# A decoder layer on eight cores: sums of the conditioning product placed elsewhere, one w_in panel loaded later, and output products cut into other parts

## The chip, the cores and the metric

The kernel runs on all 8 cores of one Trainium2 chip, two dies of four cores (0 to 3, 4 to 7). The metric is the device time in microseconds (us) of the slowest core. Each core works alone: nothing passes between cores.

## The reference

One hybrid decoder layer over 1024 rows of 1024 numbers, fp32. Three sublayers follow each other, each with its own normalisation, and each modulated by shift, scale and gate that come from one conditioning vector:

```python
mods = silu(c) @ w_ada + b_ada            # 9 vectors: sh1 sc1 gt1 sh2 sc2 gt2 sh3 sc3 gt3
u = x * (1 + sc1) + sh1
x = LN(ALPHA * x + 0.5 * (1 + gt1) * ((silu(u @ w1) * (u @ w3)) @ w2))     # FFN1, 2816 wide
u = x * (1 + sc2) + sh2
z = u @ w_in + b_in                       # q 512, k 128, v 128, pool 512 columns
a = sliding_window_attention(rope(q), rope(k), v, sinks)   # window 128, 8 heads on 2 kv heads
m = (trailing means over 2, 4, 8, 16 rows - z_pool) @ w_pool * pool_scale
x = LN(ALPHA * x + (1 + gt2) * (concat(a, m) @ w_out + b_out))             # mixer
u = x * (1 + sc3) + sh3
x = LN(ALPHA * x + 0.5 * (1 + gt3) * ((silu(u @ w1) * (u @ w3)) @ w2))     # FFN2
```

## The kernel before

**Tiling.** A core owns one tile of 128 rows (OWN). The attention and the pool also need the 128 rows ahead of it (PREV), so each core computes FFN1 and part of w_in for both tiles, and the rest for OWN alone. FFN1 runs over 11 blocks of 256 hidden columns; for a block, `up` multiplies the modulated input by a 512-column panel of w1 and w3 (lines L445 to L447), ScalarE and VectorE form the gated product (L738, L931), TensorE transposes it (L471), and `down` multiplies by the block's rows of w2 (L484 to L486). Each pass of a block for one tile is a gating e, 0 to 21 in FFN1 and from E2 = 22 on in FFN2. Each of these matmuls is done as three products of high and low halves: ScalarE makes the high half of a weight (L722 for panels, L732 for w2), VectorE the low half (`low_part` L344, `w2_low` L927). Between FFN1 and FFN2 stands the mixer: the norm (`norm_stats`, `normalise`), the w_in panels ZA, ZB and ZC (q; k, v and pool), the rotation, scores, probabilities, pool products, and the out product (L620), which is one fp32 product without halves. `stay_busy` (L520) issues matmuls whose result nobody uses.

**The conditioning sums.** mods is not a matmul: each of 18 pieces of w_ada (2 MB) is multiplied by c and summed along its rows on VectorE, in 4 group sums per piece (`ada`, L949), and `ada_store` (L963) puts a finished piece away. Pieces 0 to 3 (shift and scale of FFN1) are early. The other 14 pieces, 56 group sums, are spread over VectorE's program by the table TAKE: `more(place)` stores what the place before completed and makes as many sums as TAKE says. The places are in program order ("A", block, 0 to 2) in the FFN1 blocks 2 to 8, ("T", 0 to 4) in the last two blocks and the norm after FFN1, ("B", 0 to 6) in the mixer, ("C", block, 0 to 1) in FFN2. ("T", 4) lies between `norm_stats(1)` and `normalise(1)` of the OWN tile; ("B", 0) lies ahead of the bias and rotation of q, ("B", 1) behind them, ("B", 2) between the softmax's row maximum and its denominator.

**The loads.** All large loads are issued on one queue, SP's, in the order of LOADS: a = piece of w_ada, w = FFN1 panel, z = w_in panel (z0 ZA, z1 ZB, z2 ZC), o = half of w_out, g = FFN2 panel, d = w2 block, l = the last two w2 blocks in one buffer. Loads other than d take one of 6 raw buffers. `assign` gives each load the buffer that by `given_back` comes free first, and SP waits, in program order, until that buffer's reader is done. The POOL queue carries small loads; b_in, window and w_pool are issued there after FFN1's last down product, and the first bias addition of the mixer (`z_store(0)`, L1132) waits for all three.

**Column parts.** PARTS says in which column parts and PSUM banks a sublayer's output product is made; `norm_stats` gates, adds and takes statistics part by part.

```python
TAKE = {... ("T", 0): 5, ("T", 1): 2, ("T", 4): 1, ("B", 0): 2, ("B", 1): 3, ("B", 2): 3, ...}
halves, parts = (slice(0, H), slice(H, D)), (slice(0, H), slice(H, H + 2 * P), slice(H + 2 * P, D))
```

The functions that the change touches, with the lines of the profile:

Of the kernel before, what the change touches and what calls it, by code (L numbers as in the profile page):

```python
# [62 lines left out]
def pieces_of(unit):  # L63
# [22 lines left out]
def completed(place):  # L86
# [11 lines left out]
    "d0 w2 d1 w3 a4 d2 w4 w5 d3 a5 w6 d4 a6 a7 d5 a8 a9 d6 w7 w8 d7 w9 a10 d8 w10 a11 d9 a12 "  # L98
    "a13 d10 z0 z1 z2 o0 a14 o1 a15 g0 g1 g2 g3 d11 g4 d12 g5 g6 d13 a16 d14 g7 d15 g8 d16 g9 d17 d18 "
# [67 lines left out]
def layer(nc, t, o_out):  # L167
# [43 lines left out]
    stats = at("stats", [P, 18], f32)  # L211
# [30 lines left out]
    with ctx:  # L242
# [41 lines left out]
        halves, parts = (slice(0, H), slice(H, D)), (slice(0, H), slice(H, H + 2 * P), slice(H + 2 * P, D))  # L284
        PARTS = [list(zip(cols, banks)) for cols, banks in ((halves, (0, 1)), (halves, (2, 3)), (parts, (4, 5, 1)), (parts, (2, 3, 0)))]
# [148 lines left out]
        def _(pe):  # L434
# [39 lines left out]
            def down(e):  # L474
# [132 lines left out]
            stay_busy(2, 2)  # L607
# [63 lines left out]
            out_product(PARTS[2][0], (4, 5, 6, 7), True, False)  # L671
# [7 lines left out]
            for part in PARTS[2][1:]:  # L679
                out_product(part, (4, 5, 6, 7), True, False)  # L680
# [32 lines left out]
        def _(act):  # L713
# [10 lines left out]
            def w2_high(v, j):  # L724
                if j == 0:
# [197 lines left out]
        def _(dve):  # L923
            def w2_low(v, j0, j1):
                for j in range(j0, j1):
                    dve.wait_ge(w2h_ok, 2 * v + j + 1)
                    dve.tensor_tensor(w2_lo_of(v)[:, j], w2_raw_of(v)[:, j], w2_hi[v % 2][:, j].bitcast(f32), ALU.subtract).then_inc(w2l_ok, 1)  # L927
# [397 lines left out]
```

## Time and profile before

| | us |
|---|---|
| median of 3 runs | 424.21 |
| the 3 runs | 416.78, 424.21, 424.57 |
| the profiled execution, its own time | 421.04 |
| its span on the slowest core, core 1 | 419.1 |
| spans of the 8 cores | 405.0 to 419.1 |
| TensorE, VectorE, ScalarE busy on core 1 | 385.1, 321.8, 201.6 |
| moved by the DMA engines | 120.06 MB, mean 286 GB/s |

The span runs from a core's first to its last instruction; the 1.9 us beside it are the launch and the end. Times in the rows below are us from the start of the span of the core that is named. The granted clock is TensorE's, as a share of full speed: 1.00 is 2.4 GHz and 0.50 is 1.2 GHz; 0.81 lies between.

### The profile page before, as it was taken

The page shows a single profiled execution, that of the slowest core. Times are in us where ns is not written, and L with a number is a line of the kernel's source. Part 1 is how long each engine was busy: PE and PEld are TensorE (multiplying, and loading weights), DVE is VectorE, ACT ScalarE, POOL GpSimd, SP SyncE. Part 2 cuts the span into 40 slices and gives each one's busy share as a digit, 9 for nine tenths or more (in the row PEclk, how much of TensorE's full clock was granted, in tenths as well). Part 3 has the DMA queues.
Part 4 walks back from the last instruction along what each step waited for, and adds up shares of the span by engine and source line. Part 5 has one row for each costly group of instructions (what it writes and reads, how often), then busy time and mean ns, then how long its engine had stood idle before and what let it go on. Part 6 is the DMA issues. An engine that isn't in the chain of part 4 may idle for free.

```text
span 419.1 us, 4529 instructions; the slowest of 8 cores (405.0 to 419.1 us)
## 1 busy us (share of the span) xinstructions
PE 385.1 (92%) x1664; PEld 302.7 (72%) x1664; DVE 321.8 (77%) x503; ACT 201.6 (48%) x312; POOL 7.0 (2%) x16
## 2 busy tenths in 40 slices
PE   3438999997999999999999999799899999999995
PEld 1316588885888888888888877647588888888881
DVE  0549767755579969797999979966878989887866
ACT  2123546424534356244436462666586577666430
POOL 0000000000000000000000200000000000000000
PEclk9986999999999999999999999999888888888885
DMA  7999999999997999999899995699997999499501
GB/s 214 316 321 319 326 338 314 307 317 306 332 328 259 302 319 345 327 336 299 299 279 350 321 312 213 202 308 329 350 349 242 311 335 332 153 302 304 199 0 50
DMA packets 14119, 120.06 MB, mean 286 GB/s; under 512 B 1489, under 2 KB 2513, under 8 KB 6034
## 3 DMA queue, kind: packets, MB, share of 16 engines
q1 hardware_dynamic: 13634, 118.33, 85.7%
q0 software_dynamic: 464, 1.45, 1.2%
q8 instruction: 13, 0.21, 0.2%
q14 instruction: 8, 0.07, 0.0%
HBM read 119.25 MB, written 0.52 MB: 286 GB/s over the span
## 4 chain that ended last, share of the span: by engine, by line
PE 76%; DMA 10%; DVE 9%; ACT 2%; issue 1%; SPq 1%; POOL 0%; DVEq 0%; ACTq 0%
PE ps L445 15%; PE ps L447 14%; PE ps L446 14%; PE ps L484 8%; PE ps L486 7%; PE ps L485 7%; DMA piece<-ada 5%; DVE piece L949 4%; PE ps L620 3%; DMA w_pool<-w_pool 3%; DMA w_raw<-down 2%; PE ps L471 2%; PE ps L709 1%; DVE low L344 1%; PE ps L643 1%
## 5 line engine op out<-in xcount | busy, mean ns | idle before, releaser
L445 PE MATMUL ps<-high,u_hi 128*128 128x512 f32 (+1 forms) x296 | 123.7, 418 | 9.5 <-DVE low L344 8.9
L344 DVE TENSOR_TENSOR low<-raw,high 128x1024 fp32r<-128x1024 f32 (+1 forms) x100 | 115.3, 1197 | 11.5 <-ACT high L722 11.4
L446 PE MATMUL ps<-low,u_hi 128*128 128x512 f32 (+1 forms) x296 | 119.7, 404 | 0.0
L447 PE MATMUL ps<-high,u_lo 128*128 128x512 f32 (+1 forms) x296 | 119.7, 404 | 0.0
L722 ACT ACTIVATE high<-raw 128x1024 fp32r<-128x1024 f32 (+1 forms) x100 | 97.5, 1035 | 3.6 <-DMA raw<-up 3.3
L949 DVE SCALAR_TENSOR_TENSOR piece<-piece,c_row 128x1024 f32<-128x1024 f32 x72 | 84.6, 1218 | 15.7 <-DMA piece<-ada 15.6
L445 PEld LDWEIGHTS ps<-high,u_hi 128*128 128x128 f32 x296 | 59.1, 200 | 23.8 <-DVE low L344 10.3
L447 PEld LDWEIGHTS ps<-high,u_lo 128*128 128x128 f32 x296 | 59.0, 199 | 12.5
L446 PEld LDWEIGHTS ps<-low,u_hi 128*128 128x128 f32 x296 | 59.1, 200 | 10.6 <-issue 0.2
L484 PE MATMUL ps<-w_hi,gt_hi 128*128 128x512 f32 (+1 forms) x154 | 58.3, 378 | 3.1 <-DVE gt_lo L936 3.1
L486 PE MATMUL ps<-w_hi,gt_lo 128*128 128x512 f32 (+1 forms) x154 | 57.8, 375 | 0.0
L732 ACT ACTIVATE w_hi<-w_raw 128x1024 fp32r<-128x1024 f32 x40 | 40.2, 1054 | 29.3 <-DMA w_raw<-down 29.3
L485 PE MATMUL ps<-w_lo,gt_hi 128*128 128x512 f32 (+1 forms) x142 | 53.5, 377 | 0.0
L927 DVE TENSOR_TENSOR w_lo<-w_raw,w_hi 128x1024 fp32r<-128x1024 f32 x40 | 47.1, 1218 | 5.2 <-ACT w_hi L732 5.2
L745 ACT ACTIVATE gt_hi<-ps 128x256 fp32r<-128x256 f32 x33 | 12.6, 382 | 71.2 <-PE ps L471 71.2
L936 DVE TENSOR_TENSOR gt_lo<-ps,gt_hi 128x256 fp32r<-128x256 f32 x33 | 13.9, 422 | 35.2 <-ACT gt_hi L745 35.1
L484 PEld LDWEIGHTS ps<-w_hi,gt_hi 128*128 128x128 f32 x154 | 31.1, 202 | 9.0 <-DVE gt_lo L936 3.8
L486 PEld LDWEIGHTS ps<-w_hi,gt_lo 128*128 128x128 f32 x154 | 31.0, 202 | 5.0
L485 PEld LDWEIGHTS ps<-w_lo,gt_hi 128*128 128x128 f32 x142 | 28.4, 200 | 4.9
L738 ACT ACTIVATE gated<-ps 128x256 f32<-128x256 f32 x33 | 12.5, 385 | 31.4 <-PE ps L447 31.4
L802 ACT ACTIVATE tmp<-ps,coef 128x256 f32<-128x256 f32 x8 | 4.5, 564 | 30.9 <-DVE coef L958 21.0
L931 DVE TENSOR_TENSOR gated<-gated,ps 128x256 f32<-128x256 f32 x33 | 13.5, 415 | 6.5 <-ACT gated L738 6.4
(117 smaller groups left out, 259.5 us busy)
## 6 DMA issues: line engine op xcount, KB each, us to landing
raw<-up SPq DMA_DIRECT2D x22, 2048.0 KB, 16.0
piece<-ada SPq DMA_DIRECT2D x17, 2048.0 KB, 15.0
w_raw<-down SPq DMA_DIRECT2D x20, 1024.0 KB, 8.3
raw<-w_in SPq DMA_DIRECT2D x2, 2048.0 KB, 17.3
raw<-w_out SPq DMA_DIRECT2D x2, 2048.0 KB, 14.5
piece<-ada SPq DMA_DIRECT2D x4, 512.0 KB, 31.6
piece<-down SPq DMA_DIRECT2D x2, 1024.0 KB, 12.7
h<-x_rows SPq DMA_DIRECT2D x2, 512.0 KB, 12.1
```

The costliest lines, as they stand in the source:

```text
L344: eng.tensor_tensor(low[s][:, k, 0:n], raw[s][:, k, 0:n], high[w % HIGH][:, k, 0:n].bitcast(f32), ALU.subtract).then_inc(low_ok, 1)
L445: pe.matmul(out, x_h, high[hs][:, k, 0:n], start=(k == 0), stop=False)
L446: pe.matmul(out, x_h, low[ls][:, k, 0:n], start=False, stop=False)
L447: mm = pe.matmul(out, x_l, high[hs][:, k, 0:n], start=False, stop=(k == last))
L484: pe.matmul(out, gt_hi[e % 2][:, j], w2_hi[s][:, j, cols], start=(i == 0 and j == 0), stop=False)
L485: pe.matmul(out, gt_hi[e % 2][:, j], w2_lo_of(v)[:, j, cols], start=False, stop=False)
L486: mm = pe.matmul(out, gt_lo[e % 2][:, j], w2_hi[s][:, j, cols], start=False, stop=(last and j == 1))
L722: act.activation(high[w % HIGH][:, k, 0:width_w], raw[SLOT[n]][:, k, 0:width_w], ACT.Copy).then_inc(high_ok, 1)
L732: act.activation(w2_hi[v % 2][:, j], w2_raw_of(v)[:, j], ACT.Copy).then_inc(w2h_ok, 1)
L927: dve.tensor_tensor(w2_lo_of(v)[:, j], w2_raw_of(v)[:, j], w2_hi[v % 2][:, j].bitcast(f32), ALU.subtract).then_inc(w2l_ok, 1)
L936: dve.tensor_tensor(gt_lo[e % 2][:, :, :], src, gt_hi[e % 2][:, :, :].bitcast(f32), ALU.subtract).then_inc(gl_ok, 1)
L949: dve.scalar_tensor_tensor(row, row, 1.0, c_row[:, :], ALU.mult, ALU.mult, accum_out=out).then_inc(ada_sum, 1)
```

## The change

The time table TAKE is new. Group sums per stage go from 32 (A), 8 (T), 8 (B), 8 (C) to 32, 12, 4, 8: four sums leave the mixer and go ahead of the norm's end. Within A, ("A", 5, 1) has 4 sums in place of 2. T0 has 4 in place of 5, T1 3 in place of 2, T3 1 in place of 0, T4 4 in place of 1; B0 has 0 in place of 2, B1 keeps 3, B2 has 1 in place of 3. In FFN2's last block, ("C", 10, 0) has 2 sums in place of 0, so the last piece is stored behind `gated_low` of that block. LOADS is new: piece 4 moves to the front, some pairs are exchanged, and the panel ZC (z2) is loaded behind piece 14 and the first half of w_out. The out product is made in four parts of 256 columns in place of 512, 256, 256, and FFN2's down product in 256, 256, 512 in place of 512, 256, 256. The high halves of the last two w2 blocks lie in a buffer of their own, and the last block's halves are made one gating earlier. `stay_busy(2, 2)` ahead of q's transposes is gone.

```diff
 TAKE = {
-    ("A", 2, 0): 4, ("A", 3, 1): 2, ("A", 4, 1): 2, ("A", 4, 2): 4, ("A", 5, 0): 1, ("A", 5, 1): 2, ("A", 5, 2): 2, ("A", 6, 0): 3, ("A", 6, 2): 3,
-    ("A", 7, 1): 2, ("A", 8, 0): 3, ("A", 8, 1): 1, ("A", 8, 2): 3, ("T", 0): 5, ("T", 1): 2, ("T", 4): 1, ("B", 0): 2, ("B", 1): 3,
-    ("B", 2): 3, ("C", 2, 0): 1, ("C", 2, 1): 1, ("C", 3, 1): 1, ("C", 4, 0): 1, ("C", 9, 0): 2, ("C", 9, 1): 2,
+    ("A", 2, 0): 2, ("A", 2, 2): 2, ("A", 3, 0): 1, ("A", 3, 1): 1, ("A", 3, 2): 1, ("A", 4, 0): 4, ("A", 4, 1): 1, ("A", 5, 0): 2, ("A", 5, 1): 4,
+    ("A", 5, 2): 1, ("A", 6, 1): 1, ("A", 6, 2): 2, ("A", 7, 2): 3, ("A", 8, 0): 2, ("A", 8, 1): 2, ("A", 8, 2): 3, ("T", 0): 4, ("T", 1): 3,
+    ("T", 3): 1, ("T", 4): 4, ("B", 1): 3, ("B", 2): 1, ("C", 2, 1): 2, ("C", 5, 1): 1, ("C", 8, 0): 1, ("C", 9, 1): 2, ("C", 10, 0): 2,
 }
...
 LOADS = (
-    "d0 w2 d1 w3 a4 d2 w4 w5 d3 a5 w6 d4 a6 a7 d5 a8 a9 d6 w7 w8 d7 w9 a10 d8 w10 a11 d9 a12 "
-    "a13 d10 z0 z1 z2 o0 a14 o1 a15 g0 g1 g2 g3 d11 g4 d12 g5 g6 d13 a16 d14 g7 d15 g8 d16 g9 d17 d18 "
+    "a4 d0 d1 w2 w3 d2 w4 w5 d3 a5 d4 a6 w6 d5 a7 a8 a9 d6 w7 w8 d7 w9 a10 d8 a11 w10 d9 a12 "
+    "a13 d10 z0 z1 a14 o0 z2 g0 a15 o1 g1 g2 g3 d11 g4 g5 d12 g6 d13 a16 d14 g7 d15 g8 d16 d17 g9 d18 "
     "g10 d19 l0 a17"
 )
...
-        halves, parts = (slice(0, H), slice(H, D)), (slice(0, H), slice(H, H + 2 * P), slice(H + 2 * P, D))
-        PARTS = [list(zip(cols, banks)) for cols, banks in ((halves, (0, 1)), (halves, (2, 3)), (parts, (4, 5, 1)), (parts, (2, 3, 0)))]
+        halves, quarters = [[slice(n * D // m, (n + 1) * D // m) for n in range(m)] for m in (2, 4)]
+        parts = (*quarters[:2], halves[1])
+        PARTS = [list(zip(cols, banks)) for cols, banks in ((halves, (0, 1)), (halves, (2, 3)), (quarters, (4, 5, 1, 0)), (parts, (2, 3, 0)))]
...
+        def w2_hi_of(v):
+            return last_high[:, 2 * LAST_W2.index(v):2 * LAST_W2.index(v) + 2] if v in LAST_W2 else w2_hi[v % 2]
...
             pe.wait_ge(kt_ok, 1)
-            stay_busy(2, 2)
             pe.wait_ge(rope_ok, 3)
...
-            out_product(PARTS[2][0], (4, 5, 6, 7), True, False)
+            for part in PARTS[2][:2]:
+                out_product(part, (4, 5, 6, 7), True, False)
             values(0)
...
             values(1)
-            for part in PARTS[2][1:]:
+            pe.wait_ge(gate_ok, 4)
+            for part in PARTS[2][2:]:
                 out_product(part, (4, 5, 6, 7), True, False)
...
-                w2_low(BLOCKS + i, 0, 2)
+                if i + 1 < BLOCKS:
+                    w2_low(BLOCKS + i, 0, 2)
...
                 gated_low(e)
                 if i + 2 < BLOCKS:
                     low_part(dve, G0 + i + 2, 0, 2)
+                elif i + 2 == BLOCKS:
+                    w2_low(BLOCKS + i + 1, 0, 2)
```

The first place is the end of the norm of the OWN tile on VectorE. In the names of all these rows a number tells buffers apart; L949 is a group sum (L962 in the changed kernel), L980 to L988 are coefficients, L1033 is `normalise(1)`, L344 the first low half of panel ZB. Before:

```order
L1023 BN_STATS stats<-h_74 128x6
L1025 BN_AGGR small<-stats 128x2
L1027 TENSOR_SCALAR small<-small 128x1
L949 SCALAR_TENSOR_TENSOR piece_60,mods<-piece_60,c_row 128x1024
L980 TENSOR_SCALAR keep<-vec 128x8
L986 TENSOR_TENSOR small<-mods,vec 128x8
L988 SCALAR_TENSOR_TENSOR keep<-vec,small 128x8
L1033 TENSOR_SCALAR h_74<-h_74,small 128x512 x2
L344 TENSOR_TENSOR low_62<-raw_50,high_68 128x1024
```

Now:

```order
L1036 BN_STATS stats<-h_75 128x6
L1038 BN_AGGR small<-stats 128x2
L1040 TENSOR_SCALAR small<-small 128x1
L976 SCALAR_TENSOR_TENSOR mods<-mods,vec 128x4
L962 SCALAR_TENSOR_TENSOR piece_59,mods<-piece_59,c_row 128x1024 x4
L993 TENSOR_SCALAR keep<-vec 128x8
L999 TENSOR_TENSOR small<-mods,vec 128x8
L1001 SCALAR_TENSOR_TENSOR keep<-vec,small 128x8
L1046 TENSOR_SCALAR h_75<-h_75,small 128x512 x2
L350 TENSOR_TENSOR low_64<-raw_52,high_68 128x1024
```

A store and four sums stand between the variance and the normalisation, where one sum stood.

The second place is SP's queue at the end of FFN1. The row with w_in 128x8x256 is ZC (z2); w_out rows are the halves of w_out, up rows panels of FFN2; the bracket names what the issue waits for. Before:

```order
L377 DMA raw_53<-w_in 128x8x256 [waits ada_sum]
L377 DMA raw_51<-w_out 128x4096 [waits up_done]
L377 DMA piece_58<-ada 128x4096 [waits up_done]
L377 DMA raw_54<-w_out 128x4096 [waits ada_sum]
L377 DMA piece_55<-ada 128x4096 [waits z_done]
L377 DMA raw_52<-up 128x4096 [waits ada_sum]
```

Now:

```order
L383 DMA piece_59<-ada 128x4096 [waits ada_sum]
L383 DMA raw_51<-w_out 128x4096 [waits up_done]
L383 DMA raw_49<-w_in 128x8x256 [waits up_done]
L383 DMA raw_54<-up 128x4096 [waits ada_sum]
L383 DMA piece_59<-ada 128x4096 [waits ada_sum]
L383 DMA raw_50<-w_out 128x4096 [waits z_done]
```

ZC moved behind piece 14 and half a w_out, into a buffer that FFN1's last up product frees, and the first FFN2 panel follows it.

The third place is the softmax of the first kv head on VectorE: L1155 takes the scores under the mask, L1157 is the row maximum, L1166 the denominator, L1170 the probabilities. Before:

```order
L949 SCALAR_TENSOR_TENSOR piece_55,mods<-piece_55,c_row 128x1024
L1132 TENSOR_TENSOR z_own<-ps,b_in 128x256
L1155 COPY_PREDICATED probs<-tables,ps 128x512
L1157 TENSOR_REDUCE small<-probs 128x4
L1159 SCALAR_TENSOR_TENSOR small<-small,sinks 128x4
L1162 TENSOR_TENSOR small<-small,sinks 128x4
L963 SCALAR_TENSOR_TENSOR mods<-mods,vec 128x4
L949 SCALAR_TENSOR_TENSOR piece_55,mods<-piece_55,c_row 128x1024 x3
L1166 TENSOR_TENSOR small<-small 128x4
L1168 RECIPROCAL small<-small 128x4
L1170 TENSOR_TENSOR probs<-probs,small 128x512
```

Now:

```order
L962 SCALAR_TENSOR_TENSOR piece_59,mods<-piece_59,c_row 128x1024 x3
L1145 TENSOR_TENSOR z_own<-ps,b_in 128x256
L1168 COPY_PREDICATED probs<-tables,ps 128x512
L1170 TENSOR_REDUCE small<-probs 128x4
L1172 SCALAR_TENSOR_TENSOR small<-small,sinks 128x4
L1175 TENSOR_TENSOR small<-small,sinks 128x4
L962 SCALAR_TENSOR_TENSOR piece_59,mods<-piece_59,c_row 128x1024
L1179 TENSOR_TENSOR small<-small 128x4
L1181 RECIPROCAL small<-small 128x4
L1183 TENSOR_TENSOR probs<-probs,small 128x512
```

One sum and no store stand ahead of the denominator, where a store and three sums stood.

## Rows read from the trace of the kernel before

**Rows 1.** Spans and granted clock of the slowest core and of core 2.

```profile
core 1: 419.1 us, clock 0.924
core 2: 410.7 us, clock 0.973
```

**Rows 2.** Core 1 in stretches: busy time (instructions), granted clock, DMA share, GB/s.

```profile
280.00:290.00 10.00, 9.73 (x32) 5.92 (x33) 5.83 (x9) 8.72 (x10) 0.00 (x0) 1.00 1.01 338
290.00:300.00 10.00, 8.73 (x31) 5.52 (x30) 8.22 (x20) 2.69 (x8) 0.55 (x1) 0.81 1.00 331
```

**Rows 3.** The same view for 310 to 350 us, core 1 and core 2.

```profile
310.00:350.00 40.00, 40.00 (x182) 34.29 (x181) 36.03 (x41) 27.62 (x36) 0.00 (x0) 0.81 0.90 303
310.00:350.00 40.00, 38.22 (x192) 31.19 (x191) 38.20 (x44) 29.39 (x39) 0.00 (x0) 1.00 0.97 336
```

**Rows 4.** ScalarE, timeline: start, duration, ..., [idle before, what ended it].

```profile
96.14 2.00 ACT L732 ACTIVATE w_hi<-w_raw 128x1024 fp32r<-128x1024 f32 x2 [9.31 <-DMA w_raw<-down]
```

**Rows 5.** Block 5, timeline: VectorE's gated product, TensorE's transposes.

```profile
142.66 0.42 DVE L931 TENSOR_TENSOR gated<-gated,ps 128x256 f32<-128x256 f32 x1 [0.48 <-ACT gated L738]
144.77 0.38 PE L471 MATMUL ps<-tables,gated 128*128 128x128 f32 x2
```

**Rows 6.** End of the norm of OWN on VectorE, timeline.

```profile
240.13 1.22 DVE L949 SCALAR_TENSOR_TENSOR piece<-piece,c_row 128x1024 f32<-128x1024 f32 x1
241.81 1.00 DVE L1033 TENSOR_SCALAR h<-h,small 128x512 f32<-128x512 f32 x2
```

**Rows 7.** TensorE in that stretch: ZC for PREV, then the norm's transposes.

```profile
238.78 3.61 PE L590 MATMUL ps<-raw,tmp 128*128 128x256 f32 x16
242.51 1.06 PE L505 MATMUL ps<-tables,h 128*128 128x128 f32 x8
```

**Rows 8.** DMA issues at 213.5, 227.8 and 236.2: KB, us to landing.

```profile
raw<-w_in SPq DMA_DIRECT2D x1, 1024.0 KB, 15.8
piece<-ada SPq DMA_DIRECT2D x1, 2048.0 KB, 14.7
w_pool<-w_pool POOLq DMA_DIRECT2D x1, 256.0 KB, 13.0
```

**Rows 9.** VectorE's first bias addition of the mixer, timeline.

```profile
249.32 0.69 DVE L1132 TENSOR_TENSOR z_prev<-ps,b_in 128x512 f32<-128x512 f32 x1 [2.37 <-DMA w_pool<-w_pool]
```

**Rows 10.** Core 1 near the span's start, columns as in Rows 2.

```profile
30.00:32.00 2.00, 0.00 (x0) 0.00 (x0) 0.17 (x1) 2.00 (x4) 0.00 (x0) 0.50 1.02 344
```

**Rows 11.** TensorE in the mixer, timeline.

```profile
254.18 0.50 PE L445 MATMUL ps<-high,u_hi 128*128 128x512 f32 x1 [0.48 <-DVE low L344]
259.90 1.88 PE L520 MATMUL ps<-tables 128*128 128x512 f32 x4
261.62 0.64 PE L610 MATMUL ps<-tables,z_own 128*128 128x128 f32 x4
272.38 0.63 PE L635 MATMUL ps<-tables,probs 128*128 128x128 f32 x4 [1.60 <-DVE probs L1170]
```

**Rows 12.** VectorE in the mixer, timeline.

```profile
257.66 1.21 DVE L949 SCALAR_TENSOR_TENSOR piece<-piece,c_row 128x1024 f32<-128x1024 f32 x1
259.95 0.68 DVE L1132 TENSOR_TENSOR z_own<-ps,b_in 128x512 f32<-128x512 f32 x1
271.14 0.15 DVE L1166 TENSOR_TENSOR small<-small 128x4 f32<-128x4 f32 x1
```

**Rows 13.** ScalarE, last step of the first softmax's exponentials, timeline.

```profile
269.83 0.19 ACT L880 ACTIVATE small<-small 128x4 f32<-128x4 f32 x1
```

**Rows 14.** VectorE at the end of FFN2, timeline.

```profile
402.36 2.36 DVE L927 TENSOR_TENSOR last_low<-piece,w_hi 128x1024 fp32r<-128x1024 f32 x2 [0.53 <-ACT w_hi L732]
404.64 0.15 DVE L963 SCALAR_TENSOR_TENSOR mods<-mods,vec 128x4 f32<-128x4 f32 x1
```

**Rows 15.** TensorE at the end, timeline.

```profile
404.23 1.37 PE L498 MATMUL ps<-tables,mods 128*128 128x128 f32 x8
408.73 5.57 PE L709 MATMUL ps<-piece,ones 1*128 1x512 f32 x8
```

More of the change, by code:

```diff
@@ L186, in layer @@
     last_low = at("last_low", [P, GROUPS, D], f32r, raw_at + SLOT[PLACE["last", 0]] * KC * H * 4)
+    high_at = cur[0]
     high = [at(f"high{s}", [P, KC, H], f32r) for s in range(HIGH)]
+    last_high = at("last_high", [P, GROUPS, D], f32r, high_at + (PANELS - 2) % HIGH * KC * H * 4)
     mixed = at("mixed", [P, KC, P], f32, cur[0])
@@ L210, in layer @@
     sinks = at("sinks", [P, 2 * NH], f32)
-    stats = at("stats", [P, 18], f32)
+    stats = at("stats", [P, 24], f32)
     small = at("small", [P, 8 + 2 * 28 + KC], f32)
@@ L325, in used @@
             kind, x = STREAM[n]
-            return {"w": panel_used(x), "wo": (part_done, PARTS_BEFORE[2] + 1 + 2 * x), "ada": (ada_sum, GROUPS * (x + 1))}[kind]
+            return {"w": panel_used(x), "wo": (part_done, PARTS_BEFORE[2] + 2 + 2 * x), "ada": (ada_sum, GROUPS * (x + 1))}[kind]
         def landed(eng, n, q):
@@ L483, in down @@
                     for j in range(2):
-                        pe.matmul(out, gt_hi[e % 2][:, j], w2_hi[s][:, j, cols], start=(i == 0 and j == 0), stop=False)
+                        pe.matmul(out, gt_hi[e % 2][:, j], w2_hi_of(v)[:, j, cols], start=(i == 0 and j == 0), stop=False)
                         pe.matmul(out, gt_hi[e % 2][:, j], w2_lo_of(v)[:, j, cols], start=False, stop=False)
-                        mm = pe.matmul(out, gt_lo[e % 2][:, j], w2_hi[s][:, j, cols], start=False, stop=(last and j == 1))
+                        mm = pe.matmul(out, gt_lo[e % 2][:, j], w2_hi_of(v)[:, j, cols], start=False, stop=(last and j == 1))
                     if last:
@@ L729, in w2_high @@
                         act.wait_ge(w2_in[v % 2], 16 * (v // 2 + 1))
-                    if v >= 2:
+                    if v in LAST_W2:
+                        act.wait_ge(*panel_used(PANELS - 2))
+                    elif v >= 2:
                         act.wait_ge(*w2_used(v - 2))
-                act.activation(w2_hi[v % 2][:, j], w2_raw_of(v)[:, j], ACT.Copy).then_inc(w2h_ok, 1)
+                act.activation(w2_hi_of(v)[:, j], w2_raw_of(v)[:, j], ACT.Copy).then_inc(w2h_ok, 1)
             def silu(e):
@@ L908, in _ @@
                 silu(e)
-                for j in range(2):
-                    w2_high(BLOCKS + i, j)
+                if i + 1 < BLOCKS:
+                    for j in range(2):
+                        w2_high(BLOCKS + i, j)
                 if i + 2 < BLOCKS:
@@ L917, in _ @@
                     high_part(G0 + i + 2, 2, 4)
+                elif i + 2 == BLOCKS:
+                    for j in range(2):
+                        w2_high(BLOCKS + i + 1, j)
             for half in range(2):
@@ L1217, in _ @@
                 gate_product(e)
-                w2_low(BLOCKS + i, 0, 2)
+                if i + 1 < BLOCKS:
+                    w2_low(BLOCKS + i, 0, 2)
                 if i + 2 < BLOCKS:
@@ L1224, in _ @@
                     low_part(dve, G0 + i + 2, 2, 4)
+                elif i + 2 == BLOCKS:
+                    w2_low(BLOCKS + i + 1, 0, 2)
                 more("C", i, 1)
```

2 lines of the change are left out of this document (1 added, 1 removed).

## The prediction

> **What bounds the kernel now.** I read the spans first. Core 1 is the slowest at 419.1 us; core 2, with the same program, needs 410.7 us [rows 1]. The granted clock explains that: on core 1 it is 1.00 at 280 to 290 us and 0.81 at 290 to 300 us [rows 2], during the fp32 out product. In 310 to 350 us TensorE of core 1 is busy for all 40.00 us at 0.81 and starts 182 matmuls, core 2 starts 192 at 1.00 and is then also held by VectorE, busy 38.20 us [rows 3]. So FFN2 is bound by TensorE on the core that sets the time, and what earlier FFN2 panels would give lies in cover there. In FFN1, TensorE is busy throughout from about 99 us on; ahead of that it waits for w2 block 3, whose high halves start at 96.14 us after ScalarE's wait of 9.31 us for a DMA [rows 4]. That wait ends with the bytes ahead of it in the queue, and the same bytes are ahead of it in both orders. What is left where VectorE sets the pace is the norm after FFN1, the mixer, and the last gating. The time must move there.
>
> **Front: LOADS.** Piece 4 comes forward and pushes two FFN1 panels back by 2 MB. The gap that it may open is closed by the wait for w2 block 3, which ends at the same byte count. I take 0, with a bound of +1 us.
>
> **Block 5: four sums in ("A", 5, 1).** A sum costs 1.145 us: two of them fill 257.66 to 259.95 us [rows 12]. The gated product behind this place starts at 142.66 us after a wait of 0.48 us for ScalarE, takes 0.42 us, and TensorE transposes its result at 144.77 us [rows 5]. The slack is 144.77 - 143.08 = 1.69 us, and with the 0.48 us that VectorE waited 2.17 us. Two more sums are 2.29 us, and the extra sum of ("A", 5, 0) ahead of them pushes VectorE by about 0.5 us more. That leaves 2.29 + 0.5 - 2.17 = 0.6 us on TensorE, which has no other work there. The other places of A stay under counts that the table before already had at like places; cost 0, bound +1.
>
> **End of the norm.** T0 and T1 exchange a sum, which is 0 in all. T3 gains one and T4 three, 4 x 1.145 = 4.6 us, and a store of 0.15 us. VectorE works without a gap from FFN1's last down product to the normalisation that starts at 241.81 us [rows 6], so these 4.7 us delay the normalisation in full, to 246.5 us. TensorE multiplies ZC for PREV until 238.78 + 3.61 = 242.39 us and starts the norm's transposes at 242.51 us [rows 7], without idle between. So they start at about 247.2 us: +4.7 us. The sums of T4 need piece 14; it takes ZC's old issue at about 213.5 us, which landed in 15.8 us with 1 MB [rows 8], and the second MB adds some 3 us, so it is there at about 233 us.
>
> **ZC later.** Before, ZC's panel was issued at about 213.5 us and landed 15.8 us later, at 229.3 us. Now it waits for FFN1's last up product, at about 227.85 us, behind half a w_out. Before, piece 14 was issued at that time and landed 14.7 us later, at 242.5 us [rows 8], when the same megabytes had been moved. So I put ZC at 242.5 us: TensorE, done with up at 238.78, then idles for 3.7 us, and ZC for PREV ends at 242.5 + 3.6 = 246.1 us, still ahead of the 247.2 us at which the normalised rows arrive. Cost 0 beside the late norm. Its bounds: if it lands by 238.8 us nothing at all, and if it lands when w_pool did, see the rivals. What hides it is the norm's own delay.
>
> **q.** The first bias addition of the mixer ended a wait of 2.37 us for w_pool [rows 9], so VectorE is behind its old time by only 4.7 - 2.37 us there, and the 0.48 us (0.6 with the pipeline's refill) that TensorE waited for a low half at 254.18 us [rows 11] go: -0.6. Before, q's bias addition came at 259.95 us behind two sums [rows 12], and q's transposes at 261.62 us behind 1.88 us of `stay_busy` [rows 11]. Without the two sums the rotation is done some 2.3 us earlier, ahead of the last w_in product, which ends at 259.90; then the transposes follow the product directly, 1.7 us earlier. In all at q: +4.7 - 0.6 - 1.7 = +2.4 us. B1's sums need piece 15, which now waits for piece 14's last sum at about 246 us; with 15 us to land it is there at 261, and the first of these sums comes at about 263.5 us, so I take 0.
>
> **Probabilities.** The exponentials ended at 269.83 + 0.19 = 270.02 us [rows 13], and the denominator came at 271.14 [rows 12], behind three sums, so the sums were the later by 1.1 us. With one sum the exponentials are the later: -1.1. TensorE's transposes of the probabilities had waited 1.60 us for VectorE at 272.38 us [rows 11], so they feel it in full: they come 2.4 - 1.1 = +1.3 us late.
>
> **Out product and FFN2.** Four parts issue the same columns, and the last part has 256 columns as before, so the norm behind it starts as before: 0. FFN2's other order of parts makes the last part 512 wide, and the statistics about 0.7 us longer; they end under the rows product that TensorE runs from 408.73 us for 5.57 us [rows 15], so 0. The last block's low halves, 2.36 us at 402.36 us [rows 14], are exchanged with two sums of 2.29 us: 0. The store of the last piece came at 404.64 us [rows 14], while TensorE was spreading the gate (404.23, 1.37 us [rows 15]); behind `gated_low` it comes at about 405.1, and half of the spread and the down product behind it move by +0.6 us. Bounds of this paragraph: -0.5 to +1.
>
> **Sum.** 0.6 + 1.3 + 0.6 = +2.5 us against the profiled execution's own 421.04 us (span 419.1 and 1.9 us around it): 423.5 us. That execution lies 3.2 us under the median of the runs shown, 424.21 us; the same shift on the median gives 426.7 us. I predict 426 us. About 2% (8.5 us) is what a measurement of this kernel tells from no change, so the likeliest verdict is none, on the slower side.
>
> **Rivals.**
>
> *ZC lands with w_pool (slower).* w_pool's 256 KB, issued on POOL's queue at about 236.2 us, took 13.0 us [rows 8], to 249.2 us: the small loads and SP's queue slowed each other in just this stretch. If ZC is caught there, behind FFN2's first panel too, it lands at about 249 us, ZC for PREV ends at 252.8 us, and the norm's transposes start at 252.9, +10.4 us in place of +4.7. That is 5.7 us more. TensorE would also have stood for 10 us: near the start of the span, where it had done nothing for some us, the clock is 0.50 [rows 10], and ZC's 3.61 us [rows 7] at half clock cost up to 3.6 us more; I take 2.5. In all 426.7 + 5.7 + 2.5 = 435 us, slower by 2.5%. For it: one small load did take 13 us there. Against it: ZC is ahead of the panel in SP's queue, and the piece issued at its new time landed at 242.5. It decides from a landing at about 243.7 us. The Trainium skill, "DMA: Bandwidth & Descriptors", section "Issuing engines are not separate DMA queues", says that DMAs started by different engines run on the same 16 DMA engines and interleave; w_pool's 13.0 us for 256 KB agrees, and by it ZC would be slowed by b_in, window and w_pool in its turn, 1.4 MB in all. Those were in the queues before as well, and are in the 14.7 us that I used. Chance 0.12.
>
> *A higher clock in FFN2 (faster).* If the slowest core stayed at 1.00 as core 2 does, it would gain what separates the two, 8.4 us [rows 1]: 426.7 - 8.4 = 418 us, and from the profiled execution 423.5 - 8.4 = 415, which is 2% under the median. For it: the fall comes in the out product, whose parts change, and two of eight cores are spared. Against it: all work behind it is the same matmuls, and the slowest of six cores would have to change. Chance 0.10.
>
> *The sums at T are hidden, those of B count in full.* If VectorE had room at T that the timeline doesn't show, as with VectorE's wait of 2.37 us [rows 9] in the mixer, the norm costs 2.3 us in place of 4.7, q comes at 0 and the probabilities at -1.1: 426.7 - 2.4 = 424.3, or 422 where block 5 and the tail cost nothing. No change. Chance 0.13.
>
> *The change doesn't do what it says.* FFN2's panels come earlier into the hole of the queue, yet TensorE is busy without a gap there [rows 3], so nothing of it shows. This is part of the forecast.
>
> **How the numbers follow.** The forecast (424 to 429 us) has 0.55, the hidden sums 0.13, ZC's late landing 0.12, the higher clock 0.10; 0.10 are left for what I don't see, spread on both sides. The range goes from the higher clock's 416 us to 432 us, which leaves out the worst part of ZC's case and some of the unseen. Faster by over 2% (under 415.7): 0.10. Slower by over 2% (over 432.7): 0.11. The rest, 0.79, is within 2%.
>
> **What would show it.** In the trace of the changed kernel: ZC landing at about 242.5 us and TensorE idle before ZC for PREV by 3 to 4 us; the norm's transposes 4 to 6 us later than 242.51; q's transposes only 2 to 3.5 us later than 261.62 with no `stay_busy` ahead; the denominator directly behind the exponentials; the probability transposes 1 to 2.5 us later than 272.38; the rows product some 2.5 us later than 408.73. The prediction is wrong if ZC lands behind 244 us, if TensorE's clock falls to 0.50 in its new idle, if piece 15 is late for B1, or if fewer or more cores run FFN2 at 0.81.

## The result, and the profile after

The changed kernel took 425.2 us (median of 6 runs), the kernel before 417.89 us beside it (median of 6 runs: the three of the section on the time before, and 416.65, 417.54 and 418.24 us); the ratio is 1.0186, with a 95% interval of 1.0149 to 1.0224. It is slower by 1.9%, just inside the 2% that a measurement here can tell. In every series some executions ran with a lowered clock on part of the chip; the ratios leave them out, and where too few others are left (the first and the last series below), times stand without a ratio and no verdict is drawn from them.

The profiled execution took 424.96 us, against 421.04. The spans of the first three cores, with the mean granted clock (for [rows 1]):

```profile
core 0: 421.9 us, clock 0.965
core 1: 416.1 us, clock 0.971
core 2: 423.0 us, clock 0.963
```

Core 2 is now the slowest, 12.3 us longer than before; core 1 is 3 us shorter, at a higher mean clock. Core 1 follows, since the rows of before are its rows. TensorE at the end of FFN1 and in the mixer, timeline (for [rows 7, 11]):

```profile
245.66 6.72 PE L596 MATMUL ps<-raw,tmp 128*128 128x256 f32 x16 [8.68 <-DMA raw<-w_in]
252.22 1.04 PE L511 MATMUL ps<-tables,h 128*128 128x128 f32 x8
268.76 0.60 PE L615 MATMUL ps<-tables,z_own 128*128 128x128 f32 x4
...
278.39 0.63 PE L640 MATMUL ps<-tables,probs 128*128 128x128 f32 x4 [0.54 <-DVE probs L1183]
```

ZC for PREV, which ran without idle ahead of it, now waits 8.68 us for its panel, and then needs 6.72 us in place of 3.61. The same stretches as windows: busy time, and at the end of a row the granted clock, DMA share and GB/s:

```profile
236.00:240.00 4.00, 0.98 (x5) 0.48 (x3) 3.83 (x9) 0.00 (x0) 0.53 (x1) 1.00 1.02 293
240.00:245.00 5.00, 0.00 (x0) 0.00 (x0) 4.96 (x13) 0.00 (x0) 1.04 (x1) 0.65 1.00 291
245.00:250.00 5.00, 4.34 (x10) 3.53 (x11) 1.45 (x2) 0.00 (x0) 0.00 (x0) 0.50 0.94 340
250.00:255.00 5.00, 5.00 (x23) 3.86 (x22) 1.15 (x4) 2.06 (x6) 0.00 (x0) 0.82 0.99 341
```

TensorE stands from 237 to 245.7 us, its clock falls to 0.50, and the product runs at that clock. VectorE was done before: its normalisation started at 244.32 us.

```profile
244.32 1.00 DVE L1046 TENSOR_SCALAR h<-h,small 128x512 f32<-128x512 f32 x2
```

The loads, issues of 218 to 232 us and of 232 to 240 us (for [rows 8]): KB, us to landing.

```profile
raw<-w_in SPq DMA_DIRECT2D x1, 1024.0 KB, 19.7
...
raw<-up SPq DMA_DIRECT2D x1, 2048.0 KB, 17.0
b_in<-b_in POOLq DMA_DIRECT2D x1, 640.0 KB, 11.2
window<-window POOLq DMA_DIRECT2D x1, 512.0 KB, 16.6
w_pool<-w_pool POOLq DMA_DIRECT2D x1, 256.0 KB, 22.3
```

ZC's megabyte took 19.7 us in place of 15.8, w_pool's 256 KB 22.3 in place of 13.0. FFN2 on core 1 (for [rows 3]) shows the other side:

```profile
310.00:350.00 40.00, 39.93 (x207) 33.23 (x206) 35.35 (x40) 30.42 (x39) 0.00 (x0) 1.00 0.98 306
```

207 matmuls in place of 182, at a clock of 1.00. That holds on all eight cores of this execution. The end, VectorE and then TensorE (for [rows 14, 15]):

```profile
398.61 1.22 DVE L962 SCALAR_TENSOR_TENSOR piece<-piece,c_row 128x1024 f32<-128x1024 f32 x1
...
400.90 0.42 DVE L944 TENSOR_TENSOR gated<-gated,ps 128x256 f32<-128x256 f32 x1
401.23 1.22 DVE L962 SCALAR_TENSOR_TENSOR piece<-piece,c_row 128x1024 f32<-128x1024 f32 x1
...
403.86 0.16 DVE L976 SCALAR_TENSOR_TENSOR mods<-mods,vec 128x4 f32<-128x4 f32 x1
```

```profile
401.37 0.44 PE L477 MATMUL ps<-tables,gated 128*128 128x128 f32 x2 [0.88 <-DVE gated L944]
401.64 0.60 PE L504 MATMUL ps<-tables,mods 128*128 128x128 f32 x4
404.07 0.65 PE L504 MATMUL ps<-tables,mods 128*128 128x128 f32 x4 [1.82 <-DVE mods L976]
407.47 3.69 PE L716 MATMUL ps<-piece,ones 1*128 1x512 f32 x8
```

TensorE waits twice in the last gating: 0.88 us for the gated product, which stands behind the last low halves and two sums, and 1.82 us for the store behind two more. Before, core 1 at a clock of 0.81 had no such wait; core 3, at the higher clock, waited for the store alone:

```profile
392.32 0.65 PE L498 MATMUL ps<-tables,mods 128*128 128x128 f32 x4 [0.78 <-DVE mods L963]
```

For all cores I divided each profiled execution at the same instructions and took the median of the eight cores (us). The points are the start of the norm's transposes of PREV and of OWN, of q's and of the probabilities' transposes, the start of FFN2's first up product, the end of its last one, and the start of the rows product.

| kernel | PREV | to OWN | to q | to prob. | to FFN2 | FFN2 | to rows |
|---|---|---|---|---|---|---|---|
| before | 229.1 | 11.8 | 18.3 | 10.7 | 26.8 | 101.3 | 8.3 |
| changed | 231.1 | 22.9 | 16.5 | 9.7 | 26.3 | 92.2 | 10.3 |
| difference | +2.0 | +11.1 | -1.8 | -1.0 | -0.5 | -9.1 | +2.0 |

The sum is +2.7 us, near the 3.9 us between the two profiled executions, and less than the 7.3 us between the medians of the runs. It is the small remainder of two large terms of opposite sign.

### The profile page after: what moved, and what is told of

It reads as the page before. It is cut to its first block, busy times and chain, and to the rows that moved or that the text cites. A ratio compares the mean times of both kernels' runs of the same rounds, so it can differ in the third digit from the quotient of the medians.

```text
span 423.0 us, 4559 instructions; the slowest of 8 cores (414.5 to 423.0 us)
## 1 busy us (share of the span) xinstructions
PE 371.9 (88%) x1676; PEld 292.1 (69%) x1676; DVE 321.1 (76%) x506; ACT 201.4 (48%) x312; POOL 7.1 (2%) x16
## 4 chain that ended last, share of the span: by engine, by line
PE 65%; DMA 21%; DVE 6%; SPq 4%; issue 2%; ACT 2%; POOL 0%; ACTq 0%; DVEq 0%
PE ps L451 12%; PE ps L453 12%; PE ps L452 12%; DMA raw<-up 9%; PE ps L490 6%; PE ps L491 6%; PE ps L492 6%; DMA w_raw<-down 5%; DMA raw<-w_in 5%; PE ps L625 3%; SPq L391 3%; DMA piece<-ada 2%; DVE piece L962 2%; PE ps L596 1%; PE ps L477 1%
## 5 line engine op out<-in xcount | busy, mean ns | idle before, releaser
L451 PE MATMUL ps<-high,u_hi 128*128 128x512 f32 (+1 forms) x296 | 119.4, 403 | 13.2 <-DVE low L350 11.4
L453 PE MATMUL ps<-high,u_lo 128*128 128x512 f32 (+1 forms) x296 | 115.6, 390 | 0.0
L452 PE MATMUL ps<-low,u_hi 128*128 128x512 f32 (+1 forms) x296 | 115.5, 390 | 0.0
L962 DVE SCALAR_TENSOR_TENSOR piece<-piece,c_row 128x1024 f32<-128x1024 f32 x72 | 84.8, 1220 | 15.4 <-DMA piece<-ada 15.4
L451 PEld LDWEIGHTS ps<-high,u_hi 128*128 128x128 f32 x296 | 56.0, 189 | 28.6 <-DVE low L350 12.2
L453 PEld LDWEIGHTS ps<-high,u_lo 128*128 128x128 f32 x296 | 56.0, 189 | 12.1
L490 PE MATMUL ps<-w_hi,gt_hi 128*128 128x512 f32 (+1 forms) x142 | 53.0, 373 | 5.7 <-issue 3.3
L940 DVE TENSOR_TENSOR w_lo<-w_raw,w_hi 128x1024 fp32r<-128x1024 f32 x40 | 47.1, 1219 | 11.3 <-ACT w_hi L741 11.3
L492 PE MATMUL ps<-w_hi,gt_lo 128*128 128x512 f32 (+1 forms) x142 | 52.0, 366 | 0.0
L490 PEld LDWEIGHTS ps<-w_hi,gt_hi 128*128 128x128 f32 x142 | 26.7, 188 | 13.0 <-issue 5.7
L949 DVE TENSOR_TENSOR gt_lo<-ps,gt_hi 128x256 fp32r<-128x256 f32 x33 | 13.9, 422 | 22.9 <-ACT gt_hi L754 22.9
L492 PEld LDWEIGHTS ps<-w_hi,gt_lo 128*128 128x128 f32 x142 | 26.7, 188 | 4.9
L765 ACT ACTIVATE tmp<-ps,coef 128x128 f32<-128x128 f32 x24 | 8.7, 468 | 25.4 <-PE ps L511 25.3
```

The source lines that it names most:

```text
L451: pe.matmul(out, x_h, high[hs][:, k, 0:n], start=(k == 0), stop=False)
L452: pe.matmul(out, x_h, low[ls][:, k, 0:n], start=False, stop=False)
L453: mm = pe.matmul(out, x_l, high[hs][:, k, 0:n], start=False, stop=(k == last))
L490: pe.matmul(out, gt_hi[e % 2][:, j], w2_hi_of(v)[:, j, cols], start=(i == 0 and j == 0), stop=False)
L492: mm = pe.matmul(out, gt_lo[e % 2][:, j], w2_hi_of(v)[:, j, cols], start=False, stop=(last and j == 1))
L949: dve.tensor_tensor(gt_lo[e % 2][:, :, :], src, gt_hi[e % 2][:, :, :].bitcast(f32), ALU.subtract).then_inc(gl_ok, 1)
```

## The experiments

They came in three series, each on one chip; every kernel stands beside the kernel before on that chip.

**First series.** On this chip TensorE was granted about 0.9 throughout FFN1 and FFN2 (0.91, 0.96, 0.91 at 100 to 150, 150 to 200 and 200 to 230 us on core 2 of the first run), so FFN1 ended some 8 us later (transposes of PREV at 237 to 239 us, median of the cores). The kernel before took 427.73 us (median).

ZC's panel ahead of the first half of w_out:

```diff
-    "a13 d10 z0 z1 a14 o0 z2 g0 a15 o1 ...
+    "a13 d10 z0 z1 a14 z2 o0 g0 a15 o1 ...
```

> The changed kernel with one edit in LOADS: ZC's panel goes ahead of the first half of w_out again, into the raw buffer that this half had (z0 z1 a14 z2 o0). Theory 1, ZC's late landing is the loss: ZC lands at about 238 to 240 us on the slowest core, ZC for PREV runs at full clock right behind FFN1's last product (start 241, not 250), and the norm's transposes start when VectorE has normalised, at about 249.7 us in place of 256.1; 6 us less than the changed kernel, about 419 us, ratio to the kernel before about 1.004. Theory 2, the sums put ahead of the norm are the loss: the norm is what ends last and ZC only hides in it, at most 2 us are won, 423 us, ratio 1.014.

435.11 us. ZC ran directly behind FFN1 on all cores, and the norm's transposes then waited some 4.3 us (3.8 to 4.6) for VectorE's normalisation: 16.3 us from PREV to OWN. So with ZC in time the sums appear. But ZC was early on this chip in other runs too, so the two causes were not yet apart.

The kernel before with the changed kernel's order of loads there:

```diff
-    "a13 d10 z0 z1 z2 o0 a14 o1 a15 g0 g1 ...
+    "a13 d10 z0 z1 a14 o0 z2 g0 a15 o1 g1 ...
```

> The kernel before with one edit in LOADS: the stretch z0 z1 z2 o0 a14 o1 a15 g0 becomes the changed kernel's z0 z1 a14 o0 z2 g0 a15 o1. All sums stay where they were. Theory 1: ZC lands at about 248 to 250 us beside the small loads of the POOL queue, TensorE stands for 8 to 9 us, ZC for PREV runs at half clock (6.3 us in place of 3.6), the norm's transposes come at about 255 in place of 243 us: 10 to 12 us more than the kernel before, ratio about 1.025. Theory 2: without the moved sums most of the loss is not there: ratio under 1.008.

427.78 us. Only core 0 waited for ZC by more than 0.7 us:

```profile
245.69 6.49 PE L590 MATMUL ps<-raw,tmp 128*128 128x256 f32 x16 [3.72 <-DMA raw<-w_in]
```

There the wait was 3.72 us and the product ran at the low clock, 6.49 us. On the other cores ZC landed 9.4 to 12.0 us after its issue, where the changed kernel's first profile had 19.2 to 20.9 us on its eight cores, and it was there in time. FFN1's last up product releases ZC's issue, so a later end of FFN1 moves issue and need together; what differs is how long ZC takes. The late place alone is therefore not a loss. When it becomes one, the landings of the next run show.

The small loads held until ZC has landed:

```diff
             power(0)
             pool.wait_ge(*w2_used(BLOCKS - 1))
+            power(1)
+            landed(pool, PLACE["w", ZC], 0)
             rows(b_in[:, :], "b_in", mix_in)
...
-            power(1)
             power(2)
```

> The changed kernel, with b_in, window and w_pool issued on the POOL queue only when ZC has landed (POOL's step for the norm goes ahead of them). Theory 1a, the small loads take ZC's share of the DMA engines: ZC's megabyte needs 3 to 4 us behind the half of w_out that lands at 241.2, so it lands at 244 to 246 us in place of 249.9 and the norm's transposes start at about 250 to 252 in place of 256.1; the small loads then land at about 254 to 258 and may hold the first bias addition; 2 to 5 us less than the changed kernel, ratio to the kernel before 1.007 to 1.014. Theory 1b, ZC is late by its place in SP's queue and its packets of 1 KB alone: it lands at 249 us or later as before, and the small loads come later still, so the kernel is no faster than the changed one, ratio 1.018 or more.

435.68 us. ZC was there ahead of TensorE on six cores (the others waited 1.0 and 1.8 us), as without the edit, so the time decides nothing. The landings do. Counted from the landing of the half of w_out ahead of it, ZC's megabyte needed 2.7 to 3.2 us here, with no small load on its way, and 8.0 to 9.0 us on the eight cores of the changed kernel's first profile. The next run, on the same chip, has the small loads where the changed kernel has them. On its core 1 they were issued 3.0 us ahead of the landing of the half of w_out, and ZC needed 7.6 us. On the seven others they were issued at most 1.7 us ahead of it, and ZC needed 2.6 to 2.9 us. On core 0 of the run before, 2.2 us ahead, it needed 5.3 us. In the first profile it was 3.0 to 4.8 us ahead on every core. Issue to landing on core 3 here, then on core 1 of the next run:

```profile
raw<-w_out SPq DMA_DIRECT2D x1, 2048.0 KB, 18.3
...
raw<-w_in SPq DMA_DIRECT2D x1, 1024.0 KB, 12.8
```

```profile
raw<-w_out SPq DMA_DIRECT2D x1, 2048.0 KB, 18.8
...
raw<-w_in SPq DMA_DIRECT2D x1, 1024.0 KB, 17.9
```

This speaks for theory 1a: the small loads take ZC's share where they go out well ahead of that landing. ZC's place and its packets alone (theory 1b) cost it nothing here.

Stage C as before:

```diff
-    ("T", 3): 1, ("T", 4): 4, ("B", 1): 3, ("B", 2): 1, ("C", 2, 1): 2, ("C", 5, 1): 1, ("C", 8, 0): 1, ("C", 9, 1): 2, ("C", 10, 0): 2,
+    ("T", 3): 1, ("T", 4): 4, ("B", 1): 3, ("B", 2): 1, ("C", 2, 0): 1, ("C", 2, 1): 1, ("C", 3, 1): 1, ("C", 4, 0): 1, ("C", 9, 0): 2, ("C", 9, 1): 2,
```

> The changed kernel with the kernel before's entries of stage C in TAKE (1, 1, 1, 1, 2, 2 in blocks 2, 2, 3, 4, 9, 9), so no sum stands in FFN2's last block. Theory A: the two sums in block 10 and the store behind them hold the last gated product and the gate's spread, and cost 2 us up to the rows product and up to 1 us in it by the lower clock behind the idle: 2 to 3 us less than the changed kernel, ratio to the kernel before about 1.012. Theory B, the prediction's term: only the store is late, 0.6 us: ratio 1.017.

432.68 us. The trace is that of theory A. The rows product follows the last up product by 8.5 us (median of the cores) where the two other kernels with the changed stage C had 11.6 and 11.5. On core 3 the store no longer holds anything: the gate is spread in one go, and only the gated product still waits.

```profile
407.61 0.44 PE L477 MATMUL ps<-tables,gated 128*128 128x128 f32 x2 [1.05 <-DVE gated L944]
407.88 1.04 PE L504 MATMUL ps<-tables,mods 128*128 128x128 f32 x8
```

**Second series.** TensorE at 1.00 in FFN1, as in the first profiles. The kernel before took 420.6 us (median of five runs). First the changed kernel again, without an edit.

> The changed kernel without an edit, beside the next three. If TensorE reaches FFN1's end early (clock 1.00 throughout FFN1), ZC lands some 8 us behind it, as in its first profile: ratio 1.018. If TensorE is slower in FFN1, as in the four runs before, ZC's landing is hidden and the ratio is made by the sums ahead of the norm (4 us) and the last block (2 to 3 us): again 1.014 to 1.020, with the time in other places.

426.79 us, ratio 1.0191 (1.004 to 1.0341). ZC was waited for by 7.5 to 9.2 us over the eight cores; the stages are those of the table within 0.8 us.

The sums of T and B as before:

```diff
-    ("T", 0): 4, ("T", 1): 3, ("T", 3): 1, ("T", 4): 4, ("B", 1): 3, ("B", 2): 1,
+    ("T", 0): 5, ("T", 1): 2, ("T", 4): 1, ("B", 0): 2, ("B", 1): 3, ("B", 2): 3,
```

> The changed kernel with the kernel before's entries of stages T and B in TAKE (T0 5, T1 2, T4 1, B0 2, B1 3, B2 3), so four sums fewer stand ahead of the norm and two again ahead of q. Theory of the sums: where ZC lands in time, the norm's transposes come 4 to 5 us earlier, the mixer gives back 2 to 3 of them (q behind two sums, denominator behind three): 1.5 to 3 us less than the changed kernel. Theory of ZC: where ZC lands last, the norm's transposes stay where they are (the sums were hidden in that wait) and the two sums ahead of q cost 1 to 2 us: no gain, or slower by up to 2 us.

430.9 us, ratio 1.031 (1.0147 to 1.0473): its shortest run, 428.8 us, is longer than the longest of the changed kernel on this chip, 427.8. TensorE on core 2, the slowest:

```profile
250.45 6.46 PE L596 MATMUL ps<-raw,tmp 128*128 128x256 f32 x16 [8.90 <-DMA raw<-w_in]
...
274.93 0.63 PE L615 MATMUL ps<-tables,z_own 128*128 128x128 f32 x4 [1.48 <-DVE z_own L1161]
```

The wait for ZC is unchanged, so the four sums were free there; behind q they cost again 1.7 us, and 1.2 us ahead of the probabilities (medians 18.2 and 10.8 us in place of 16.5 and 9.6). On cores 2 to 4 the stage to the probabilities took 13 us; on core 2 the granted clock was 0.69 at 275 to 279 us and 0.57 at 279 to 284 us there, where the run without an edit had 1.00. This is the theory of ZC.

ZC early and stage C as before, both edits at once:

> The changed kernel with two edits at once: ZC's panel ahead of the first half of w_out, and the kernel before's entries of stage C. If both costs are real and separate: ZC never ends the wait ahead of its product, the rows product follows the last up product by about 8.5 us in place of 10 to 12; what is left is the sums ahead of the norm, 2 to 4 us. Ratio to the kernel before 1.005 to 1.010, where the changed kernel has 1.018. If the loss were spread elsewhere (front, block 5), the ratio stays above 1.012.

424.9 and 425.1 us, ratio 1.0159 (0.9922 to 1.0395), too wide to tell it from 1.018. The trace tells what happened. TensorE on core 7, then VectorE:

```profile
243.52 3.61 PE L596 MATMUL ps<-raw,tmp 128*128 128x256 f32 x16
251.68 1.94 PE L511 MATMUL ps<-tables,h 128*128 128x128 f32 x8 [4.54 <-DVE h L1046]
266.66 0.80 PE L451 MATMUL ps<-high,u_hi 128*128 128x512 f32 x1 [4.29 <-DVE low L350]
```

```profile
264.16 0.69 DVE L1145 TENSOR_TENSOR z_prev<-ps,b_in 128x512 f32<-128x512 f32 x1 [7.59 <-DMA w_pool<-w_pool]
```

ZC's wait went, the sums appeared behind it (4.54 us), and then w_pool: VectorE waits 7.59 us for it, TensorE stands behind VectorE. From OWN's transposes to q's it is 24.4 us in place of 16.5. A wait was exchanged for another. w_pool had 256 KB and came last while half a w_out, the first FFN2 panel and piece 15 were on their way; the hold of the third series, which keeps the panel and what follows it back, takes this wait away. The last block did not do as expected: the rows product followed the last up product by 10.1 us in the median (8.7 to 11.3), not 8.5. The store's wait was gone on all cores, but the gated product, behind the low halves that are now made one gating earlier, waited 1.1 to 1.8 us.

The kernel before with the mixer's part of the change:

```diff
-            stay_busy(2, 2)
             pe.wait_ge(rope_ok, 3)
...
-    ... ("T", 4): 1, ("B", 0): 2, ("B", 1): 3, ("B", 2): 3,
+    ... ("T", 4): 1, ("B", 1): 3, ("B", 2): 2, ("B", 3): 3,
```

> The kernel before, with the part of the change that the trace shows as a gain and none of its cost: no stay_busy ahead of q's transposes, and the eight sums of stage B at B1 3, B2 2, B3 3 in place of B0 2, B1 3, B2 3; T and C and LOADS as before. If the sums ahead of q and of the denominator held TensorE: q's transposes come 1.7 us earlier, the probabilities' 2.5, the three sums at B3 give back about 1 us at the second mask: 1.5 us less than the kernel before, ratio 0.996. If the mixer's end is set elsewhere (the loads of w_out, the clock after idle): ratio 1.000.

419.71 us, ratio 1.0036 (0.9972 to 1.01): no difference that can be told. The mixer did get shorter, 16.6 + 9.6 + 27.7 = 53.9 us in place of 55.8, but FFN2 ran at 0.81 on six of eight cores here as in the first profile of the kernel before, and 1.9 us is less than the runs scatter.

**Third series.** The kernel before had one run to compare with, 419.1 us; the changed kernel without an edit did not run on this chip.

The changed kernel with SP's queue held ahead of the first FFN2 panel:

```diff
             def load(n):
                 kind, x = STREAM[n]
+                if (kind, x) == ("w", G0):
+                    sp.wait_ge(mix_in, 48)
```

> The changed kernel with one wait added: SP's queue holds the first FFN2 panel (g0, and what stands behind it) until b_in, window and w_pool have landed. ZC keeps its late place. Theory, too many bytes at once: between FFN1's last up product and the mixer's first bias addition ZC, the small loads and g0 share the DMA engines; without g0, w_pool lands at 248 to 250 us in place of 260, ZC at 246 to 248 in place of 250 to 252, and the norm's transposes come 2 to 4 us earlier than in the changed kernel: ratio to the kernel before 1.010 to 1.015. Rival, ZC's packets or its place alone: ZC lands where it did, ratio 1.019.

421.2 and 422.0 us. ZC's wait was 7.3 us in the median of the cores (5.3 to 8.4), in place of 8.4 in the first profile: 1.1 us less, where 2 to 4 were expected. TensorE on core 2:

```profile
246.61 6.47 PE L598 MATMUL ps<-raw,tmp 128*128 128x256 f32 x16 [7.04 <-DMA raw<-w_in]
```

So the panel behind ZC takes a small part of its time. Counted from the landing of the half of w_out, ZC still needed 6.2 to 8.3 us, and in that stretch only the small loads were on their way beside it. The stage to OWN was 21.5 us, by half a microsecond to one and a half shorter than without the hold.

The same hold, and ZC ahead of the half of w_out:

> The changed kernel with ZC's panel ahead of the first half of w_out and the same wait ahead of g0. Theory: ZC's wait is gone, and the wait for w_pool that took its place (7.6 us where ZC alone was moved) is gone too; what is left ahead of the mixer is the sums, 4 to 5 us of idle on TensorE ahead of the norm's transposes, of which the mixer gives back 2 to 3. Five to six us less than the changed kernel, ratio 1.005 to 1.009. Rival, the sums are the whole loss: ratio 1.016 or more.

420.5, 421.0 and 423.3 us. Now both loads are in time, and the sums are what is left, on core 2:

```profile
244.27 1.94 PE L513 MATMUL ps<-tables,h 128*128 128x128 f32 x8 [4.55 <-DVE h L1048]
```

To OWN 16.3 us, to q 18.6: 11.8 + 4.5 and 24.4 - 5.8. The hold removed the wait for w_pool, the sums cost 4.5 us. Behind their idle the granted clock was 0.50 at 244.3 to 246.2 us and 0.59 up to 248 us on core 2, which goes with the 2 us that the stage to q has above 16.5.

The same with stage C as before:

> The kernel of the run before with the kernel before's entries of stage C as well. The rows product follows the last up product by 8.5 us in place of 10 to 12: 2 to 3 us less again, ratio 0.998 to 1.003. If the last block cost only the 0.6 us of the prediction, 1.004 to 1.008.

417.1 and 419.3 us. To rows 10.2 us in the median, 8.6 to 11.2 over the cores, not the 8.5 us expected: as where both edits were made without the hold, the gated product still waits, by up to 1.8 us.

Last, the changed kernel's front, stage A and parts, with the loads from z0 to g1, stage C and T as before, and stage B as in the mixer's kernel above:

```diff
-    "a13 d10 z0 z1 a14 o0 z2 g0 a15 o1 g1 ...
+    "a13 d10 z0 z1 z2 o0 a14 o1 a15 g0 g1 ...
```

> The changed kernel's parts, front and stage A, with the kernel before's loads from z0 to g1, its stage C and its T sums, and the eight sums of stage B at B1 3, B2 2, B3 3. No ZC wait, no w_pool wait beyond 2 us, no late norm, no late last block: the mixer 1.5 to 2 us shorter than in the kernel before. If the three costs named are all there is, ratio 0.994 to 1.000; if the front, block 5 or the four parts cost something of their own, 1.002 to 1.006.

416.2 to 422.0 us (three runs), the kernel before 419.1 in one: no gain and no loss can be told. Its stages up to the probabilities, 11.8, 16.6 and 9.6 us, are as short as in any kernel here; PREV's transposes come at 232.1 us. But the wait for w_pool, expected to stay within 2 us, was 3.43, 4.92 and 7.55 us on cores 1, 3 and 6, and core 6 is the slowest; VectorE there:

```profile
256.69 0.69 DVE L1145 TENSOR_TENSOR z_prev<-ps,b_in 128x512 f32<-128x512 f32 x1 [7.55 <-DMA w_pool<-w_pool]
```

No kernel here was shown to beat the kernel before.

## Why the prediction was right, and where it was not

The verdict (within 2%, on the slower side) and the time (426 us, measured 425.2) hold, but not by the sum that led to them.

- **The step that failed is "ZC later", taken at 0.** It said that ZC lands when the same megabytes had landed before, at 242.5 us, and is covered by the late norm. On core 1 it landed 19.7 us after its issue at about 226 us, TensorE waited 8.68 us, and the half clock behind the idle cost 3.1 us more (6.72 in place of 3.61). What went wrong: the megabytes were the same, but not their order beside the small loads. Before, on core 1, the half of w_out landed 0.5 us behind the issue of the first small load, and piece 14 landed (242.5 us) ahead of b_in (244.0). Now it landed 3.4 us behind that issue, b_in landed at 244.4 us, and ZC at 245.6. ZC needed 9.0 us behind the half of w_out here; in the first series it needed 7.6 us on the core where the small loads were out 3.0 us ahead, and 2.7 to 3.2 us where they were held, so they took the time. It was the first rival, given 0.12, and nearly its numbers: +10.4 us and 2.5 for the clock forecast, +11.1 us in all measured at OWN's transposes over the cores. The DMA rule of the Trainium skill that was weighed there ("DMA: Bandwidth & Descriptors", section "Issuing engines are not separate DMA queues": transfers from different engines interleave on the same DMA engines) spoke for that rival, and the wait for w_pool that came when ZC moved ahead agrees with it.
- **The sums ahead of the norm: right in size, not in place.** 4.7 us forecast; 16.3 - 11.8 = 4.5 us where nothing else waits. In the changed kernel they are hidden in ZC's wait, as the run with the sums put back showed.
- **q and the probabilities: right.** From OWN's transposes to q's -2.3 us forecast, -1.8 measured; to the probabilities -1.1 and -1.0. The denominator now stands directly behind the exponentials. The run with these sums put back costs 1.7 and 1.2 us.
- **FFN2: a rival came true.** The higher clock (0.10) was there on all cores: -9.1 us between the two profiles. With it ZC's rival did not reach 435 us. But it is not the change's alone. In the second series the shortest run of the kernel before, 416.09 us, has a mean clock of 0.967 to 0.985 on its eight cores; a core that ran FFN2 at 0.81 has 0.92 to 0.93. Against that run the changed kernel (425.4 to 427.8 us, 0.959 to 0.980) is 9.3 to 11.8 us longer, about the table's sum without FFN2, +11.8 us. So that run, of which there is no trace, very likely kept the higher clock too.
- **The last gating: mis-sized.** +0.6 us forecast, +2.0 measured. The exchange of the last low halves against two sums was taken at 0 since the row was read at a clock of 0.81, where TensorE came late; at 1.00 the gated product is late by 0.88 us, and the store's wait is 1.82 us where core 3 of before had 0.78. Where the clock fell behind these waits (0.50 at 410 to 413 us on core 0) it was 2.1 to 3.5 us (11.8 on cores 0 and 2, in place of 8.3 and 9.7). The sums are not all of it: with stage C as before and the higher clock in FFN2 the stage still took 10.1 and 10.2 us, and the gated product waited behind the low halves.
- **Front and block 5: somewhat low.** +0.6 us with bounds to +2.6; +2.0 in the median, from -2.0 to +5.7 over the cores. Block 5 shows a wait of 0.26 us. In the front TensorE has a new wait of 0.2 to 2.0 us at 69 to 74 us for the low half of a panel, which the wait for w2 block 3 was to close.
- **Four parts: right**, 0 forecast, -0.5 us measured.

So the time was right by luck, twice. Between the two profiles the +2.5 us came near the +3.9 measured because an unseen loss of 6 to 7 us beyond the norm and a gain of 9 us in FFN2, to which the prediction gave 0.10, cancelled. And the 426 us stand on a median of 424.21 us, of which two of three runs were near 424; with three more runs, 416.65 to 418.24, it is 417.89. By the medians of the runs the change costs 7.3 us, three times the +2.5 forecast. What sets FFN2's clock stays open: the fastest runs of before have no profile, and no run here switches the clock by itself.

## What to carry to other kernels

When a load moves later, list everything that every queue has on its way in that stretch and bound the landing by the slowest of these rows, not by a count of megabytes on one queue; what decided here was whether the small loads went out some 3 us ahead of the landing of the load in front. A landing that misses costs the wait and the lower clock behind it. When several delays lie over each other, taking the last one away shows the next (here ZC, then w_pool, then the sums), so each has to be priced by a run in which the others are gone. Work that is put into the last block has nothing behind it to hide in.

## What the runs showed of the hardware

The granted clock in FFN2 differs between pairs of neighbouring cores. In the profiled execution of the kernel before, cores 2 and 3 kept 1.00 and 0.97 at 320 to 385 us and the six others had 0.81; in the mixer's kernel cores 4 and 5 kept 0.97. FFN2 took 101.3 us on a core at 0.81 and 91.4 to 93.4 at the higher clock. The Trainium skill, "TensorE: Matmul & The Clock Gate", Part 1, has the limit at 13/16 for a whole die; here two cores of a die stayed out of it, so the measurement decides. In the six kernels of the second and third series in which TensorE stood 4 us or more ahead of the mixer, FFN2 took 91.7 to 92.9 us in the median. Of the two others the mixer's kernel had 101.3, and the last kernel 96.2 us at a granted clock of 0.95 to 1.00 on all cores. So the higher clock came without such a pause too; what causes it was not tested. After such a pause the clock was 0.50: on core 2 of the kernel with ZC ahead and the hold the norm's transposes took 1.94 us behind 4.55 us of idle, in place of 1.06.
